# Separate semaphores for the first loads, and the delta rule's inverse turned instead of multiplied

**Profiler page.** One profiled execution on the slowest core, in us unless ns is written; L12 is line 12 of the kernel. 1 busy time (PEld: TensorE's weight loads), 2 busy tenths in 40 slices (PEclk: granted clock), 3 DMA queues, 4 the chain that ended last, 5 costly groups with the idle time before them and its releaser, 6 DMA issues.

```text
span 3757.3 us, 44601 instructions
## 1 busy us (share of the span) xinstructions
PE 3615.0 (96%) x18532; PEld 3032.7 (81%) x18532; DVE 1652.1 (44%) x2745; ACT 1406.3 (37%) x2460; POOL 281.2 (7%) x262
## 2 busy tenths in 40 slices
PE   7999998999999999999999999888999998899999
PEld 6888877888888888877688888777888877688887
DVE  3332456553324332654843324675433246653332
ACT  3322464342224322535633224355422244543221
POOL 0000003300000000003500000130000002200000
PEclk9999999999999999999999999989999999899999
DMA  4333311023333332332133332210233322003332
GB/s 136 97 96 95 92 54 49 12 91 96 100 96 96 97 100 90 90 87 61 34 95 97 100 96 80 58 46 1 90 99 98 96 70 64 23 23 101 96 98 87
DMA packets 235976, 299.27 MB, mean 80 GB/s; under 512 B 10240, under 2 KB 180352, under 8 KB 235776
## 3 DMA queue, kind: packets, MB, share of 16 engines
q1 hardware_dynamic: 235632, 295.71, 26.1%
q10 hardware_dynamic: 144, 0.72, 0.1%
HBM read 294.29 MB, written 2.10 MB: 79 GB/s over the span
## 4 chain that ended last, share of the span: by engine, by line
PE 83%; DVE 9%; ACT 6%; issue 1%; POOL 0%; DMA 0%; SPq 0%; DVEq 0%; ACTq 0%
PE ps L334 13%; PE ps L336 13%; PE ps L335 13%; PE ps L373 7%; PE ps L375 7%; PE ps L374 7%; PE ps L603 3%; PE ps L605 3%; PE ps L604 3%; PE ps L920 2%; PE ps L1195 2%; PE ps L885 2%; PE ps L667 1%; PE ps L668 1%; PE ps L669 1%
## 5 line engine op out<-in xcount | busy, mean ns | idle before, releaser
L334 PE MATMUL ps<-r_X,r_WS 128*128 128x512 f32 x2208 | 863.3, 391 | 5.3 <-DVE f_AR L821 2.3
L279 DVE TENSOR_TENSOR r_WS<-f_W,r_WS 128x1024 fp32r<-128x1024 f32 (+2 forms) x561 | 655.1, 1206 | 474.6 <-ACT r_WS L270 474.4
L336 PE MATMUL ps<-r_X,r_WS 128*128 128x512 f32 x2208 | 859.6, 389 | 0.0
L335 PE MATMUL ps<-r_X,r_WS 128*128 128x512 f32 x2208 | 859.2, 389 | 0.0
L270 ACT CAST r_WS<-f_W 128x1024 fp32r<-128x1024 f32 (+2 forms) x561 | 549.9, 1026 | 386.5 <-DMA f_W<-in_ffn_w_down 204.1
L334 PEld LDWEIGHTS ps<-r_X,r_WS 128*128 128x128 f32 x2208 | 414.6, 188 | 90.5 <-DVE f_AR L821 3.1
L336 PEld LDWEIGHTS ps<-r_X,r_WS 128*128 128x128 f32 x2208 | 414.5, 188 | 86.7
L335 PEld LDWEIGHTS ps<-r_X,r_WS 128*128 128x128 f32 x2208 | 414.7, 188 | 85.1
L748 DVE TENSOR_TENSOR f_AR<-ps,f_AR 128x512 f32<-128x512 f32 x132 | 91.3, 691 | 801.2 <-PE ps L336 760.0
L735 ACT CAST r_AR<-f_AR 128x512 fp32r<-128x512 f32 x132 | 81.9, 621 | 801.6 <-DVE f_AR L748 801.6
L373 PE MATMUL ps<-r_WS,r_AR 128*128 128x512 f32 x688 | 268.6, 390 | 1.3 <-DVE r_AR L1483 1.3
(11 more groups left out here) (377 smaller groups left out, 4941.5 us busy)
## 6 DMA issues: line engine op xcount, KB each, us to landing
f_W<-in_ffn_w_gate SPq DMA_DIRECT2D x88, 512.0 KB, 3.7
f_W<-in_ffn_w_up SPq DMA_DIRECT2D x88, 512.0 KB, 3.7
f_W<-in_ffn_w_down SPq DMA_DIRECT2D x88, 512.0 KB, 3.7
f_W<-in_w_gate_up SPq DMA_DIRECT2D x88, 512.0 KB, 3.5
f_W<-in_w_down SPq DMA_DIRECT2D x44, 512.0 KB, 3.8
f_W<-in_odd_w_in SPq DMA_DIRECT2D x40, 512.0 KB, 3.7
f_W<-in_even_w_in SPq DMA_DIRECT2D x24, 512.0 KB, 3.7
f_W<-in_w_in SPq DMA_DIRECT2D x20, 512.0 KB, 3.7
```

The lines of the kernel that those rows point to most:

```text
L279: q.e.tensor_tensor(l, M.raw_of(t), h.bitcast(F32), ALU.subtract).then_inc(*q.up("w_lo", t))
L334: q.e.matmul(bank, wh[:, k - k0, js], x[0][:, k, :], start=(k == 0), stop=False)
L335: q.e.matmul(bank, wh[:, k - k0, js], x[1][:, k, :], start=False, stop=False)
L336: mm = q.e.matmul(bank, wl[:, k - k0, js], x[0][:, k, :], start=False, stop=(k == nk - 1))
```

**Old kernel.**

| | before |
|---|---|
| time, median of 3 runs (us) | 3754.64 (3754.3 to 3759.27) |
| profiled execution: time, span (us) | 3759.11, 3757.3 |
| TensorE busy (share of the span) | 3615.0 us (96%) |
| VectorE, ScalarE, GpSimd busy | 44%, 37%, 7% |
| mean granted TensorE clock | 0.983 |
| chain that ended last, share on TensorE | 83% |

**Reference program.**

```python
def rmsnorm(x, w):
    xf = x.astype(jnp.float32)
    y = xf * lax.rsqrt(jnp.mean(xf * xf, axis=-1, keepdims=True) + NORM_EPS)
    return (y * w.astype(jnp.float32)).astype(x.dtype)
```

```python
    a_mat = jnp.where(strict, jnp.einsum('bnhid,bnhjd->bnhij', k_beta, kc) * decay, 0.0)
    t_mat = a_mat + jnp.eye(B_CHUNK, dtype=a_mat.dtype)
    u = lax.linalg.triangular_solve(t_mat, vc * bc, left_side=True, lower=True, unit_diagonal=True)
    w = lax.linalg.triangular_solve(t_mat, k_beta * jnp.exp(gc)[..., None], left_side=True, lower=True,
                                    unit_diagonal=True)
```

**Change tried.** The first loads are issued in another order, with one semaphore for each token block (`in_x0` to `in_x3`), one for the identity, the epsilon and the column parameters (`in_k`), and one for the other constants and the row parameters (`in_r`), which are issued after the first six weight blocks; token blocks 2 and 3 go just before weight blocks 2 and 3. In the first join some weight splits move behind the norm of a token block, and a square root that loads ScalarE's table is placed ahead. In the delta rule the product l2 and VectorE's update of Xi go; in their place XX is turned by four transposes after its update, and ScalarE copies the result to Xi; each such step has one turn more. The output is stored in halves of 512 columns.

```diff
@@ -30,7 +30,7 @@
     0, 6, 70, 134, 166, 198, 262, 326, 390, 422, 454, 486, 518)
 R_N = R_L + 2 * L_N
 
-K_ID, K_TRI, K_ONE, K_LOW, K_CAUS, K_R64, K_R32, K_SEL, K_EPS, K_N = (0, 128, 256, 384, 512, 1024, 1088, 1120, 1126, 1128)
+K_ID, K_EPS, K_TRI, K_ONE, K_LOW, K_CAUS, K_R64, K_R32, K_SEL, K_N = (0, 128, 130, 258, 386, 514, 1026, 1090, 1122, 1128)
 E_M1, E_LV, E_CM, E_N = 0, 128, 896, 1408
 
 Q_FQ, Q_FK, Q_FV, Q_FF, Q_DQ, Q_DK, Q_DV, Q_SQ, Q_SK, Q_SV, Q_IQ, Q_IK, Q_IW, Q_N = (
@@ -488,7 +488,7 @@
         return
     xn = xn_of(M, n)
     if n < 0:
-        q.wait_ge("in")
+        q.wait_ge(f"in_x{m}")
     else:
         q.wait_ge("j_h0", n, m)
         q.wait_ge("j_h1", n, m)
@@ -559,9 +559,13 @@
         norm_act(q, M, n, m)
         if m == 2:
             turned_act(q, M, n, 0)
-        split_hi(q, M, t + 1 + m if m != 2 else t + 2)
+        if n >= 0 or m >= 2:
+            split_hi(q, M, t + 1 + m if m != 2 else t + 2)
         next_act(q, M, n, m)
-        split_hi(q, M, t + 1 + m)
+        if n >= 0 or m:
+            split_hi(q, M, t + 1 + m if n >= 0 or m > 1 else t + 1)
+    if n < 0:
+        q.wait_ge("in_r", "rowp")
     if n < 9:
         q.e.activation(M.wm, M.rp(0, 1), ACT.Silu)
     turned_act(q, M, n, 1)
@@ -576,9 +580,11 @@
         norm_dve(q, M, n, m)
         if m == 2:
             turned_dve(q, M, n, 0)
-        split_lo(q, M, t + 1 + m if m != 2 else t + 2)
+        if n >= 0 or m >= 2:
+            split_lo(q, M, t + 1 + m if m != 2 else t + 2)
         next_dve(q, M, n, m)
-        split_lo(q, M, t + 1 + m)
+        if n >= 0 or m:
+            split_lo(q, M, t + 1 + m if n >= 0 or m > 1 else t + 1)
     turned_dve(q, M, n, 1)
 
 
@@ -1236,7 +1242,7 @@
             yield
             B = bank(c, ("l1", s), ("d_a", c, "y", s))
             q.wait_ge("d_g", c, "lt", s)
-            q.wait_ge("d_v", c, "x", s - 1)
+            q.wait_ge("d_a" if s > 1 else "d_v", c, "x", s - 1)
             per_head(B, c, ("l1", s), R.LT, R.Xi)
             yield
             B3 = bank(c, ("l3", s), ("d_v", c, "xx", s))
@@ -1245,9 +1251,12 @@
                 q.wait_ge("d_a", c, "xx")
             else:
                 q.wait_ge("d_v", c, "xx", s - 1)
+            per_head(B3, c, ("l3", s), R.Y, R.XX)
             if s < 6:
-                per_head(bank(c, ("l2", s), ("d_v", c, "x", s)), c, ("l2", s), R.XX, R.Y)
-            per_head(B3, c, ("l3", s), R.Y, R.XX)
+                yield
+                B = bank(c, ("xt", s), ("d_a", c, "x", s))
+                q.wait_ge("d_v", c, "xx", s)
+                turned(B, c, ("xt", s), R.XX)
         yield
         B = bank(c, "bw", ("d_a", c, "wt"))
         q.wait_ge("d_v", c, "xx", 6)
@@ -1308,6 +1317,9 @@
             yield
             copied(R.Y, c, (("l1", s), "y", s))
             yield
+            if s < 6:
+                yield
+                copied(R.Xi, c, (("xt", s), "x", s))
         yield
         copied(R.WT, c, ("bw", "wt"))
         yield
@@ -1369,14 +1381,11 @@
         for s in range(1, 7):
             yield
             yield
-            if s < 6:
-                q.wait_ge("d_p", c, ("l2", s))
-                q.wait_ge("d_v", c, "x", s - 1)
-                e.tensor_tensor(R.Xi, R.Xi, M.ps("d_p", c, ("l2", s))[:, :],
-                                ALU.subtract).then_inc(*q.up("d_v", c, "x", s))
             q.wait_ge("d_p", c, ("l3", s))
             e.tensor_tensor(R.XX, R.XX, M.ps("d_p", c, ("l3", s))[:, :],
                             ALU.subtract).then_inc(*q.up("d_v", c, "xx", s))
+            if s < 6:
+                yield
         yield
         yield
         q.wait_ge("d_p", c, "bv")
@@ -2829,38 +2840,45 @@
 
 
 def pe(q, M):
-    q.wait_ge("in")
+    q.wait_ge("in_k", "colp")
     turned_pe(q, M, -1, 0)
     for n, st in enumerate(M.kinds):
+        if n == 1:
+            q.wait_ge("in_r", "rowp")
         {"ffn": ffn_pe, "even": even_pe, "odd": odd_pe, "mix": mix_pe}[st["kind"]](q, M, n)
 
 
 def act(q, M):
-    q.wait_ge("in")
+    q.wait_ge("in_k", "colp")
+    q.e.activation(M.wm, M.IDN[:, 0:1], ACT.Sqrt)
     join_act(q, M, -1)
     for n, st in enumerate(M.kinds):
         {"ffn": ffn_act, "even": even_act, "odd": odd_act, "mix": mix_act}[st["kind"]](q, M, n)
 
 
 def dve(q, M):
-    q.wait_ge("in")
+    q.wait_ge("in_k", "colp")
     join_dve(q, M, -1)
+    q.wait_ge("in_r", "rowp")
     for n, st in enumerate(M.kinds):
         {"ffn": ffn_dve, "even": even_dve, "odd": odd_dve, "mix": mix_dve}[st["kind"]](q, M, n)
 
 
 def pool(q, M):
-    q.wait_ge("in")
+    q.wait_ge("in_r", "rowp")
     for n, st in enumerate(M.kinds):
         {"ffn": join_pool, "even": even_pool, "odd": odd_pool, "mix": mix_pool}[st["kind"]](q, M, n)
 
 
 def sp(q, M):
     e, a = q.e, M.a
-    e.dma_start(M.H, a["x"].rearrange("b (m p) d -> p (b m) d", p=P)).then_inc(*q.up("in", "x", by=16))
-    e.dma_start(M.KCt[:, :], a["consts"]).then_inc(*q.up("in", "consts", by=16))
-    e.dma_start(M.CPt[:, 0:C_N], a["colp"]).then_inc(*q.up("in", "colp", by=16))
-    e.dma_start(M.RPt[:, 0:R_N], a["rowp"].partition_broadcast(P)).then_inc(*q.up("in", by=16))
+
+    def tokens(m):
+        e.dma_start(M.H[:, m, :], a["x"][0, m * P:(m + 1) * P, :]).then_inc(*q.up(f"in_x{m}", by=16))
+    e.dma_start(M.KCt[:, 0:K_TRI], a["consts"][:, 0:K_TRI]).then_inc(*q.up("in_k", "consts", by=16))
+    tokens(0)
+    e.dma_start(M.CPt[:, 0:C_N], a["colp"]).then_inc(*q.up("in_k", "colp", by=16))
+    tokens(1)
     rows = {M.first[n] + (len(st["tiles"]) - {"even": 8, "odd": 12}[st["kind"]] if st["kind"] != "ffn" else 8): n for n, st in enumerate(M.kinds)
             if st["row"] is not None}
     done = None
@@ -2875,15 +2893,21 @@
                 q.wait_ge("s_y", 15, 0)
             e.dma_start(M.WR[:, 0:D], M.kinds[n]["row"].partition_broadcast(P)).then_inc(*q.up("row", n, by=16))
             done = n
+        if t in (2, 3):
+            tokens(t)
+        elif t == SLOTS:
+            e.dma_start(M.KCt[:, K_TRI:K_N], a["consts"][:, K_TRI:K_N]).then_inc(*q.up("in_r", "consts", by=16))
+            e.dma_start(M.RPt[:, 0:R_N], a["rowp"].partition_broadcast(P)).then_inc(*q.up("in_r", "rowp", by=16))
         if t >= SLOTS:
             q.wait_ge("w_used", t - SLOTS)
         dst = M.raw_of(t).rearrange("p (k n) -> p k n", n=width)
         e.dma_start(dst, src.rearrange("(k p) n -> p k n", p=P)).then_inc(*q.up(f"w_raw{t % SLOTS}", t, by=16))
-    for m in range(4):
-        q.wait_ge("j_h0", 9, m)
-        q.wait_ge("j_h1", 9, m)
-        e.dma_start(M.out[0, m * P:(m + 1) * P, :], M.H[:, m, :]).then_inc(*q.up("out", m, by=16))
-    q.wait_ge("out", 3)
+    for h in range(2):
+        for m in range(4):
+            q.wait_ge(f"j_h{h}", 9, m)
+            e.dma_start(M.out[0, m * P:(m + 1) * P, h * 512:(h + 1) * 512],
+                        M.H[:, m, h * 512:(h + 1) * 512]).then_inc(*q.up("out", h, m, by=16))
+    q.wait_ge("out", 1, 3)
 
 
 def build(nc, a, out):
```

**Estimate beforehand.** TensorE's fixed-order work was taken to bound behind the first product, and a stream's own chain the changed delta-rule steps. The gains 12 + 4 + 0.5 us were summed to about 3738.5 us, range 3732 to 3745.

**Effect.** About level: a run takes 0.39% less time than it did.

The changed kernel took 3741.41 us (median of 5 runs, 3738.13 to 3746.86) against 3756.76 for the kernel before (5 runs, 3754.3 to 3759.27). The ratio is 0.9961, interval 0.995 to 0.9972: 14.7 us faster, 10.5 to 18.8. The profiled execution took 3738.31 us with a span of 3736.5, which is 20.8 us under the span before.

The account below looks back on a forecast made before the run.

Parts of the forecast that it names:

- The start: Before TensorE's first product: earlier landings and a shorter ScalarE chain bring it from 25.89 to near 14 us, gaining 12 us.
- The delta rule: In ten inverse steps: TensorE's work falls 0.9 us, a stream's chain then bounds at about 5.0; 4 us saved, 9 at most.
- The last store: At the kernel's end: the last update releases 256 KB instead of 512, saving 0.5 us.

**Why the prediction held, and where its terms were off.**

**The start.** The prediction said that ScalarE would begin near 5 us, that the chain behind it would lose a weight cast and a table load, that the first product would come near 14 us, and that nearly the whole 12 us would be kept. In the trace ScalarE was released at 5.26, the first product came at 13.31 instead of 25.89, and the turning of the second half of the tokens, which TensorE does 72 products later, at 23.99 instead of 36.92; with the start of the change alone the kernel took 10.9 us less (7.5 to 14.3). This is the main cause of the gain of 14.7 us: TensorE, busy nearly throughout behind its first product, begins 12.6 us sooner. Its two halves were tried apart: with the new loads but ScalarE's old order the first product came at 21.14 us, with the old loads but the new order at 20.44. Two details were off. The prediction counted one table load on the chain, and two left it. The estimate that the second token block would land at 6.3 us was optimistic: with the start of the change alone, and in a second trace of the changed kernel, ScalarE waited for it until 8.1, and the first product came 0.3 to 0.4 us later.

The two table loads that left the chain took 1.28 us each in the rows. The Trainium skill, page "ScalarE: Activation LUTs", section "What ACT_TABLE_LOAD costs", gives about 1283 ns for the load itself, with which the trace agrees, and a drain of about 1380 ns on top, which these rows do not show, and the rows decide: the table load at 17.41 stood between work that ended at 17.39 and ScalarE's next work at 18.70.

**The delta rule.** The rule builds its inverses in steps, for two streams of chunks that TensorE takes in turn; the change touches ten steps. The prediction said that TensorE was the bound, at 5.4 us a step of both streams, that four transposes in place of four products would take 0.9 off its work, and that a stream's own chain (product, copy, product, update, transposes, copy) would then bound at about 5.0: 4 us in ten steps. The mechanism was right, the size was not. The step fell from 5.41 to 5.17 us, and the whole rule by 2.3 us (116.4 to 114.1). The chain was added up too short: the prediction's own pieces (0.9, 0.58, 0.9, 0.69, 0.44 and 0.58) make 4.1, and its six handovers of some 0.2 bring them to 5.3, which would have saved about 1 us in all. In the trace the pieces took the 4.1, the six handovers 1.06 together, from 0.05 to 0.25 each, and the chain 5.16. With the added copy cut from 0.59 to 0.37 us the step fell, so the chain does hold it, but only to 5.05: there the other stream's transposes in TensorE's queue held it, a second bound that the prediction did not name.

Even these 2.3 us are not safe. In four traces with the old rule it took 116.3 to 117.0 us, in three with the new one (one of them with half of the added copy left out) 114.0 to 114.1; but in a second trace of the changed kernel it took 116.2, as the granted clock read 0.83 for 20 us between the first chunks of the two streams and the second. With the delta rule's part alone the time was between 0.8 us faster and 6.4 us slower. Why it shows no gain was not settled. The runs' mean granted clock gives a lead: it was 0.983 or 0.984 in all ten runs of the delta rule's part alone, but in only ten of the 31 runs of the kernel before. These ten took 3758.6 us on average and the runs of the part alone 3757.1, while the other 21 runs of the kernel before, at 0.985 to 0.988, took 3754.2. A gain handed back to the clock would fit this; no experiment shows it.

**The last store.** 0.5 us was forecast, from the halved transfer; the stretch from the last update's end to the end of the span fell from 3.07 to 2.45 us. In the five traces with whole token blocks stored it was 3.0 to 3.1, in the three with halves 2.4 to 2.5; in the time the store was not tried alone.

**The sum.** 12.9 (the start, read at the turning of the second half of the tokens), 2.3 (the delta rule) and 0.6 (the store) make 15.8 us by the traces, where the forecast had 16.5, and 14.7 (10.5 to 18.8) by the times; 3738.5 us was forecast, with a range from 3732 to 3745, and 3741.41 measured. (16.5 off the median of 3754.64 makes 3738.1, not 3738.5.) The start gave 0.9 us more than forecast and the delta rule 1.7 less, so it was luck that the sum came out closer than this term. By the times only the start is shown: with it alone the kernel took 10.9 us less, with all three parts 14.7 and, measured again, 15.0, and these intervals overlap; the rest is read from the traces. The two profiled spans differ by 20.8 us, but 5 of these lie in stretches of the same code; the 1431 to 1439 us from the "mix" layers on, in eight traces, differ by up to 7.7 us.

**What to carry to other kernels.**

In this kernel, whose TensorE is busy for 96% of the span, a microsecond won before the first product was kept: 12.2 us there were still 12.0 at the turning of the second half of the tokens, and 10.9 in the time (7.5 to 14.3). Follow the chain from the last landing to the first product, and take away both the loads that are not needed yet and the work of the engine that stands in front of the norm; here the two together gave 12.6 us at the first product, apart 4.75 and 5.45. Where two streams take turns on a full engine, add up a stream's own chain, with every handover, before taking work from that engine: here 0.9 us of TensorE's work went from a step of both streams, and the step fell by 0.24. A difference between two profiled executions has to be split by stretches first: code that did not change can hold a quarter of it.

**What the runs showed of the hardware.**

The first products ran at the lower of TensorE's two levels for 4.8 us in the kernel before, 4.0 in the changed one, and not at all in two others: the one with the old loads and the new order, and the changed one with half of the delta rule's added copy left out. There the turning of the second half of the tokens came 9.6 us after the first product, against 10.7 to 11.6 in the others. TensorE had only done the same sixteen transposes ahead, but the last eight of them already took less, 1.61 and 1.85 us against 1.97. The Trainium skill, page "TensorE: Matmul & The Clock Gate", section "Part 1: The HAM clock gate", says that the number of slow products of one kernel varies from run to run; the traces agree: the changed kernel had them for 4.0 us in one trace (until 17.3) and for 4.8 in another (until 18.5).

The profile's granted clock does not show this: it stood at 1.00 while products of 256 columns came 0.21 us apart. Inside the kernel it does move: in the same 50 us of unchanged work in the first "mix" layer it was 0.80 in the trace of the kernel before and 0.86 in that of the changed one.
